# Strassen's seven block products in the second halves of a squared-ReLU MLP, with the weight sums made on GpSimd

## The diff under test

In the first three quarters of the last MLP the second half (1024 hidden x 1024 outputs, for 512 tokens) is cut into 2 x 2 blocks on both sides and made of seven block products (of 24 matmuls, one chunk each) in place of eight, by Winograd's form of Strassen's scheme. Four of the seven left factors are sums of activation blocks, made on GpSimd in this MLP and split into high and low parts by ScalarE and VectorE; four of the right factors are sums of weight blocks. GpSimd makes those during the first MLP and stores them to device memory; the stream takes them from there. VectorE adds each product's two banks to the output, the last product's to two places. The fourth quarter is as before. The load of `rc` comes after the weight sums.

```diff
+SEVEN = 3
+FFN1_AT = [FFN1_CHUNK + 11 * q for q in range(SEVEN + 1)]
+ALL_CHUNKS = FFN1_AT[SEVEN] + 8
+HALF = T // 2
+PIECES = CHUNK // T
...
+        sums_of_blocks = nc.dram_tensor("sums_of_blocks", (SEVEN, 4, P, CHUNK), F32).ap()
+        FACTORS = ((0, False), (1, False), (1, True), (0, True), (3, True), (3, False), (2, True))
+        def chunk_source(c):
+            if c < FFN1_CHUNK:
+                return weights[c][:, :size(c)]
+            q = min((c - FFN1_CHUNK) // 11, SEVEN)
+            i = c - FFN1_AT[q]
+            if q < SEVEN and i >= 4:
+                k, is_sum = FACTORS[i - 4]
+                if is_sum:
+                    return sums_of_blocks[q, k]
+                i = 4 + k
+            return weights[FFN1_CHUNK + 8 * q + i]
...
+        def blocks_of(q, t):
+            early, late = slice(t * P, (t + 1) * P), slice(HALF + t * P, HALF + (t + 1) * P)
+            def summed(i):
+                return [(S_high[:, i, k, early], S_low[:, i, k, early]) for k in range(4)]
+            return ([(AH[:, k, early], AL[:, k, early]) for k in range(4)],
+                    [(AH[:, 4 + k, early], AL[:, 4 + k, early]) for k in range(4)],
+                    [(AH[:, 4 + k, late], AL[:, 4 + k, late]) for k in range(4)],
+                    summed(0), summed(1), summed(3), summed(2))
+        SEVEN_BANKS = ((4, 5), (6, 7), (0, 1), (2, 3), (4, 5), (2, 3), (4, 5))
+        ADDED = (False, False, False, False, True, True, True)
+        def seven_pe(pe, use, c, q, done):
+            for i, banks in enumerate(SEVEN_BANKS):
+                ci = c + 4 + i
+                chunk_ready(pe, ci)
+                for t, b in enumerate(banks):
+                    u = use.next(b)
+                    if u > 1:
+                        pe.wait_ge(S(f"acc_free{b}"), u - 1)
+                    for k, (xh, xl) in enumerate(blocks_of(q, t)[i]):
+                        if t == 0 and i < 2:
+                            pe.wait_ge(S("a_lo"), done + 4 * i + k + 1)
+                        if t == 0 and i == 3:
+                            pe.wait_ge(S("sums_lo"), 4 * q + k + 1)
+                        wh, wl = (w[ci % RING][:, k * T:(k + 1) * T] for w in (WH, WL))
+                        mm = pe.matmul(bank[b][:], xh, wh, start=(k == 0 and not ADDED[i]), stop=False, skip_group_check=True)
+                        if t == 0 and k == 0:
+                            mm.then_inc(S("chunk_left"), 1)
+                        pe.matmul(bank[b][:], xh, wl, start=False, stop=False, skip_group_check=True)
+                        mm = pe.matmul(bank[b][:], xl, wh, start=False, stop=(k == 3), skip_group_check=True)
+                    mm.then_inc(S(f"acc_full{b}"), 1)
+        def seven_act(act, use, c, q):
+            sums_high(act, q, 3)
+            for i, banks in enumerate(SEVEN_BANKS):
+                split_hi(act, c + 6 + i)
+                for b in banks:
+                    use.next(b)
+        def sums_high(act, q, k):
+            act.wait_ge(S("s_step"), 16 * q + 4 * k + 4)
+            nc.scalar.activation(S_high[:, :, k, :], S_both[:], ACT.Copy).then_inc(S("sums_hi"), 1)
+        def sums_low(dve, q, k):
+            dve.wait_ge(S("sums_hi"), 4 * q + k + 1)
+            nc.vector.tensor_tensor(S_low[:, :, k, :], S_both[:], S_high[:, :, k, :], ALU.subtract).then_inc(S("sums_lo"), 1)
+        ADDENDS = (((0, 0, 1),), ((0, 0, 1),), ((1, 0, -1),), ((1, 1, 1),), ((0, 1, 1),), ((0, 1, 1),), ((1, 0, 1), (1, 1, 1)))
+        added = {}
+        def seven_dve(dve, use, c, q):
+            sums_low(dve, q, 3)
+            for i, banks in enumerate(SEVEN_BANKS):
+                split_lo(dve, c + 6 + i)
+                for t, b in enumerate(banks):
+                    u = use.next(b)
+                    dve.wait_ge(S(f"acc_full{b}"), u)
+                    for tokens, outputs, sign in ADDENDS[i]:
+                        to = fT[:, 2 * tokens + t, outputs * T:(outputs + 1) * T]
+                        last = added.get((tokens, outputs, t))
+                        added[tokens, outputs, t] = b, u
+                        if last:
+                            dve.wait_ge(S(f"acc_free{last[0]}"), last[1])
+                        if not last:
+                            ins = nc.vector.tensor_scalar(to, bank[b][:], float(sign), None, ALU.mult)
+                        else:
+                            ins = nc.vector.tensor_tensor(to, to, bank[b][:], ALU.add if sign > 0 else ALU.subtract)
+                    ins.then_inc(S(f"acc_free{b}"), 1)
+        def activation_sums(pool):
+            for q in range(SEVEN):
+                for k in range(4):
+                    n = 4 * q + k
+                    pool.wait_ge(S("a_square"), 8 * QUARTERS + 8 * q + 4 + k + 1)
+                    if n:
+                        pool.wait_ge(S("sums_lo"), n)
+                    a11, a21 = first_squared[:, k, 0:HALF], first_squared[:, k, HALF:T]
+                    a12, a22 = squared[:, k % 2, 0:HALF], squared[:, k % 2, HALF:T]
+                    nc.gpsimd.tensor_tensor(S_both[:, 0, :], a21, a22, ALU.add).then_inc(S("s_step"), 1)
+                    nc.gpsimd.tensor_tensor(S_both[:, 2, :], a11, a21, ALU.subtract).then_inc(S("s_step"), 1)
+                    pool.wait_ge(S("s_step"), 4 * n + 1)
+                    nc.gpsimd.tensor_tensor(S_both[:, 1, :], S_both[:, 0, :], a11, ALU.subtract).then_inc(S("s_step"), 1)
+                    pool.wait_ge(S("s_step"), 4 * n + 3)
+                    nc.gpsimd.tensor_tensor(S_both[:, 3, :], a12, S_both[:, 1, :], ALU.subtract).then_inc(S("s_step"), 1)
+        def weight_sums(pool):
+            pieces = [(q, slice(j * T, (j + 1) * T)) for q in range(SEVEN) for j in range(PIECES)]
+            def load(n):
+                q, cols = pieces[n]
+                if n >= 2:
+                    pool.wait_ge(S("sums_stored"), 16 * (n - 1))
+                at = FFN1_CHUNK + 8 * q + 4
+                pool.dma_start(block[n % 2][:], weights[at:at + 4, :, cols].rearrange("k p c -> p k c")
+                               ).then_inc(S(f"block_loaded{n % 2}"), 16)
+            load(0)
+            for n, (q, cols) in enumerate(pieces):
+                if n + 1 < len(pieces):
+                    load(n + 1)
+                pool.wait_ge(S(f"block_loaded{n % 2}"), n // 2 * 16 + 16)
+                b11, b21, b12, b22 = (block[n % 2][:, i, :] for i in range(4))
+                nc.gpsimd.tensor_tensor(b11, b12, b11, ALU.subtract).then_inc(S("sum_step"), 1)
+                pool.wait_ge(S("sum_step"), 4 * n + 1)
+                nc.gpsimd.tensor_tensor(b12, b22, b12, ALU.subtract).then_inc(S("sum_step"), 1)
+                pool.wait_ge(S("sum_step"), 4 * n + 2)
+                nc.gpsimd.tensor_tensor(b22, b22, b11, ALU.subtract).then_inc(S("sum_step"), 1)
+                pool.wait_ge(S("sum_step"), 4 * n + 3)
+                nc.gpsimd.tensor_tensor(b21, b22, b21, ALU.subtract).then_inc(S("sum_step"), 1)
+                pool.wait_ge(S("sum_step"), 4 * n + 4)
+                pool.dma_start(sums_of_blocks[q, :, :, cols].rearrange("k p c -> p k c"), block[n % 2][:]
+                               ).then_inc(S("sums_stored"), 16)
+            pool.wait_ge(S("sums_stored"), 16 * len(pieces))
...
+                    if q < SEVEN:
+                        seven_pe(pe, use, c, q, done)
+                    else:
+                        out_by_token_pe(pe, use, c, done)
...
+                        n = HALF if layer and q < SEVEN and j < 4 else T
+                        nc.scalar.activation(AH[:, j, :n], relu[:, j % 2, :n], ACT.Square).then_inc(S("a_hi"), 1)
...
+                    if layer and q < SEVEN and j > 4:
+                        sums_high(act, q, j - 5)
+                if layer and q < SEVEN:
+                    seven_act(act, use, c, q)
+                elif layer:
+                    out_by_token_act(act, use, c, q)
             if not layer:
...
+                        n, square = T, squared[:, j % 2, :]
+                        if layer and q < SEVEN and j < 4:
+                            n, square = HALF, first_squared[:, j, :]
+                        if layer and q + j // 6:
+                            dve.wait_ge(S("s_step"), 16 * min(q, SEVEN) + (4 * (j - 5) if j >= 6 and q < SEVEN else 0))
+                        nc.vector.tensor_tensor(square, relu[:, j % 2, :], relu[:, j % 2, :], ALU.mult).then_inc(S("a_square"), 1)
                         dve.wait_ge(S("a_square"), done + j + 1)
                         dve.wait_ge(S("a_hi"), done + j + 1)
-                        nc.vector.tensor_tensor(AL[:, j, :], squared[:, j % 2, :], AH[:, j, :],
-                                                ALU.subtract).then_inc(S("a_lo"), 1)
+                        nc.vector.tensor_tensor(AL[:, j, :n], square[:, :n], AH[:, j, :n], ALU.subtract).then_inc(S("a_lo"), 1)
...
+                        split_lo(dve, c + j // 2 + 2)
+                    if layer and q < SEVEN and j > 4:
```

(89 more changed lines are left out.)

## The program it belongs to

```python
def sq_relu_mlp(x, w_in, w_out):        # w_in 1024 x 4096, w_out 4096 x 1024
    return jnp.square(jax.nn.relu(x @ w_in)) @ w_out

for layer in range(2):
    hn = rms_norm(h, norm_mix_pre[layer])
    m = mixer_ab(hn, ...) if layer % 2 == 0 else mixer_ret(hn, ...)
    h = h + rms_norm(m, norm_mix_post[layer])
    f = sq_relu_mlp(rms_norm(h, norm_ffn_pre[layer]), ffn_w_in[layer], ffn_w_out[layer])
    h = h + rms_norm(f, norm_ffn_post[layer])
```

## The kernel as it stood

| | |
|---|---|
| time, median of 3 runs | 1487.45 us (1484.16 to 1488.33) |
| time of the profiled execution | 1489.23 us |
| its span | 1487.4 us |
| TensorE (PE) busy | 1451.0 us, 98% |
| VectorE (DVE) busy | 827.5 us, 56% |
| ScalarE (ACT) busy | 509.6 us, 34% |
| GpSimd (POOL) busy | 68.9 us, 5% |
| granted TensorE clock, mean | 0.985 |
| chain that ended last | PE 93%, DVE 4%, ACT 1% |
| memory read, written | 122.10 MB, 2.10 MB |

### Profiler output for the unedited kernel

The page is one execution under the profiler, slowest core; times in us unless marked ns, Lnnn a source line. Parts: engine busy times, 40 slices in busy tenths (PEclk is TensorE's granted clock), DMA queues, the critical chain, the costliest instruction groups (busy, mean ns, idle before and its releaser), DMA issues.

```text
span 1487.4 us, 21897 instructions
## 1 busy us (share of the span) xinstructions
PE 1451.0 (98%) x9722; PEld 1196.1 (80%) x9722; DVE 827.5 (56%) x1038; ACT 509.6 (34%) x590; POOL 68.9 (5%) x65
## 2 busy tenths in 40 slices
PE   9999999998999999998999999999998999999997
PEld 6777787777888888887888888888887888888886
DVE  7758686767645354444746454454437545254455
ACT  7545454533312122223344332423433313122222
POOL 0000000013000000001200000000013000000000
PEclk9989999998999999998999999999998999999999
DMA  5202120102323232231222122122121322323221
GB/s 186 72 18 77 31 77 32 72 30 87 126 87 111 85 109 89 89 109 64 86 77 85 57 96 103 58 91 107 57 85 55 130 85 89 110 85 113 85 98 72
DMA packets 19726, 125.61 MB, mean 84 GB/s; under 512 B 2288, under 2 KB 2288, under 8 KB 5808
## 3 DMA queue, kind: packets, MB, share of 16 engines
q1 hardware_dynamic: 19088, 121.29, 22.9%
q0 software_dynamic: 544, 2.91, 0.6%
HBM read 122.10 MB, written 2.10 MB: 83 GB/s over the span
## 4 chain that ended last, share of the span: by engine, by line
PE 93%; DVE 4%; ACT 1%; issue 1%; POOL 0%; DVEq 0%; POOLq 0%
PE bank L342 21%; PE bank L345 20%; PE bank L348 20%; PE bank L546 4%; PE bank L543 4%; PE bank L547 4%; PE bank L1481 2%; PE bank L1478 2%; PE bank L1475 2%; PE bank L793 2%; PE bank L356 1%; PE bank L800 1%; PE bank L1511 1%; PE bank L1510 1%; PE bank L1509 1%
## 5 line engine op out<-in xcount | busy, mean ns | idle before, releaser
L342 PE MATMUL bank<-XH,WH 128*128 128x512 f32 x944 | 379.1, 402 | 14.7 <-DVE XL L435 12.6
L345 PE MATMUL bank<-XL,WH 128*128 128x512 f32 x944 | 370.6, 393 | 0.0
L348 PE MATMUL bank<-XH,WL 128*128 128x512 f32 x944 | 370.6, 393 | 0.0
L315 DVE TENSOR_TENSOR WL<-raw,WH 128x2048 fp32r<-128x2048 f32 (+1 forms) x111 | 249.7, 2251 | 177.4 <-ACT WH L309 177.4
L309 ACT ACTIVATE WH<-raw 128x2048 fp32r<-128x2048 f32 (+1 forms) x111 | 208.2, 1877 | 277.5 <-DMA raw<-weights 277.5
L342 PEld LDWEIGHTS bank<-XH,WH 128*128 128x128 f32 x944 | 179.5, 190 | 59.5 <-issue 20.3
L345 PEld LDWEIGHTS bank<-XL,WH 128*128 128x128 f32 x944 | 179.7, 190 | 37.9 <-issue 1.9
L348 PEld LDWEIGHTS bank<-XH,WL 128*128 128x128 f32 x944 | 179.1, 190 | 38.4
L659 ACT ACTIVATE AH<-relu 128x512 fp32r<-128x512 f32 x64 | 40.5, 633 | 250.0 <-DVE relu L684 250.0
L684 DVE SCALAR_TENSOR_TENSOR relu<-bank,rB 128x512 f32<-128x512 f32 x64 | 44.2, 690 | 100.0 <-PE bank L348 100.0
L342 PE MATMUL bank<-AH,WH 128*128 128x512 f32 x256 | 99.6, 389 | 0.0
(11 more groups left out here) (329 smaller groups left out, 2037.3 us busy)
## 6 DMA issues: line engine op xcount, KB each, us to landing
raw<-weights SPq DMA_DIRECT2D x107, 1024.0 KB, 4.8
raw<-weights SPq DMA_DIRECT2D x8, 512.0 KB, 4.9
h<-x_fm SPq DMA_DIRECT2D x4, 512.0 KB, 8.1
out_tm<-hT SPq DMA_DIRECT2D x8, 256.0 KB, 2.1
rc<-ret_const POOLq DMA_DIRECT2D x1, 1536.0 KB, 6.9
pp<-pairs POOLq DMA_DIRECT2D x4, 199.0 KB, 4.3
cst<-const SPq DMA_DIRECT2D x1, 641.0 KB, 12.0
gain_row<-last_gain POOLq DMA_DIRECT2D x1, 512.0 KB, 3.5
```

The source lines that it names most:

```text
L315: nc.vector.tensor_tensor(WL[i][:, :n], raw[i][:, :n], WH[i][:, :n], ALU.subtract).then_inc(S("w_lo"), 1)
L342: mm = pe.matmul(bank[b][:], wh, xh, start=(k == 0), stop=False)
L345: mm = pe.matmul(bank[b][:], wh, xl, start=False, stop=False)
L348: mm = pe.matmul(bank[b][:], wl, xh, start=False, stop=(k == len(xs) - 1))
```

## Expected

TensorE was taken to bound the kernel in the last MLP. 1487.45 us, less 16.3 for dropped matmuls, plus 13.2 for waits and 0.6 for weight sums, gave 1485 us, range 1476 to 1492.

## Timing with the edit

Change in run time: +1.3%.

The changed kernel takes 1507.86 us (median of 4 runs, 1503.5 to 1511.31), against 1486.73 us of the kernel before (4 runs): a ratio of 1.0132, 95% interval 1.011 to 1.0153. It is slower by 21.1 us; 1485 us was forecast, with a range to 1492. The profiled execution took 1503.5 us, span 1501.7 us, the fastest of the four.

A forecast was written before the change was run, and what follows sets the result against it.

The forecast's parts named there:

- the sums in series: Last MLP, each quarter: four tiles share one buffer, 2.9 us of GpSimd sums a tile, delaying the third product's block.
- the third tile's unit: Last MLP: the count starts at the end of matmul unit 6; GpSimd sums the third tile to 10.0 us.
- GpSimd's undisturbed row: Last MLP: profile row of 1.29 us for a GpSimd operation, halved to about 0.7 us per 256-column sum.
- the likeliest case: Whole kernel: within 0.3% of before, chance 0.53, 1485 us predicted, with no term for a lower TensorE clock.
- the strongest way to the other side: Last MLP: GpSimd at 1.56 us, TensorE losing clock after waits, about 7 us each, 1493 us; chance of slower 0.14.

## Looking back

### Why the prediction was wrong

**The main cause.** The seven products do give back their 16.3 us, but TensorE now waits ahead of the third product of each quarter, 8.3, 5.05 and 5.06 us in the trace, until the low part of that product's weight block is made, and runs at the lower clock behind each wait. The block stands on ScalarE behind the last of four tiles of activation sums, which pass one after another through GpSimd, ScalarE and VectorE. With GpSimd's sums cut to 16 of 256 columns in all but the first tile, and all else as in the change, the waits fell to 4.2, 0.4 and 0.4 us and the time to 1487.5 us, from 1505.8 of the changed kernel beside it. These 18.3 us are all of the loss there, since the kernel before took 1487.8. Without the weight sums, and with the activation sums as they are, the kernel still took 1503.8 us, 17.2 more than the kernel before beside it.

**That TensorE bounds the last MLP, and that 72 matmuls fewer are worth 16.3 us.** Right. Matmuls started every 0.2266 us before and after. With the short sums the last MLP took 333.3 us against 339.2: 16.3 us less, and 10.3 us more lost in the waits and the clock that remain (339.2 - 16.3 + 10.3 = 333.2).

**That the wait stands ahead of the third product, for a block held up by the sums in series.** Right, in place and in mechanism: the chain that ended last runs through exactly these steps. When only the order was changed, the block's two parts ahead of the last sums', the waits there were 3.1, 0 and 0 us and the time was 1494.7 us; the wait left over moved to the fourth product, 2.1 us in each quarter.

**That this wait is 4.4 us in each quarter, 13.2 in all.** This step failed in size; it measured 18.4 us, and 3.9 of the 5.2 us between lie in the first quarter. The prediction counted from the third tile's unit on and put every tile of sums at 2.9 us, 0.7 us an operation, from half the width of GpSimd's undisturbed row. In the second and third quarters that is where the chain begins, and the count came within 0.7 us: the third tile's sums took 3.8 us, two operations of them 1.2 us each beside VectorE's square and low part, and the fourth tile's 2.9. The first quarter isn't like the others. Its first four units end together and VectorE falls behind, so the sums of all four tiles lie on the chain, and they took 6.0, 5.9, 3.8 and 2.9 us. What stretched them were VectorE's operations: the same operation on GpSimd took 0.74 us alone and 2.78 us beside a split, while VectorE's squares and low parts rose from 0.69 to as much as 1.12 us. VectorE in turn stood waiting for the sums, and TensorE waited 2.8 us for an activation tile in the first quarter, which the prediction left out; with the short sums that wait was 0.2 us. It left out a wait of 1.2 us for a bank too, which the short sums left at 1.0.

**That the clock costs nothing in the likeliest case.** This step failed as well. The lower clock was named in the strongest way to the other side, with 7 us a quarter for the waits and 1493 us in all; any slowdown over 0.3% had a chance of 0.14. Behind every wait of 5 us and more TensorE's granted clock stood near its lower level: 7, 12 and 11 matmuls began 0.35 to 0.59 us apart in place of 0.23, 6.4 us in all (one such stretch of 5.7 us had a granted clock of 0.53). Behind the wait of 2.8 us it stayed up. This agrees with the Trainium skill (TensorE: Matmul & The Clock Gate, "What's actually happening"), which has the clock go to half when the engine was idle and back once it is busy; its two levels, 1.2 and 2.4 GHz, are those of the trace.

**That the weight sums cost 0 to 1 us.** Wrong in size where they stand alone. Added to the kernel before and nothing else, they cost 7.3 us (1495.2 against 1487.8), and their transfers without the operations 4.1 us. They did end well inside the first MLP, as was said, but on the way they slowed VectorE, whose low parts took 1.00 us on the mean in place of 0.69, and made the weight chunks land later, so that TensorE waited 1.5 to 3.8 us for an activation tile in the first quarter. With the slow matmuls behind it this wait cost 1.8 to 7.0 us in five traces. In the changed kernel leaving the weight sums out saved 0.8 to 3.9 us against the kernel before beside it, which the noise doesn't part from nothing. Where the rest of the 7.3 us lies stays open.

**What the sum should have been.** In the last MLP, 16.3 us less and 29.8 more: 18.9 for the block waits, 4.3 for the two small waits, 6.4 for the lower clock, 0.2 in single matmuls. That is 13.5 us where the prediction had 3.1 less, and the two traces differ there by 13.7. The medians differ by 21.1; the profiled run after was the fastest of its four and the profiled run before was 2.5 us above its median, and what the other runs lost besides isn't shown by a trace. Those after ran at a mean clock of 0.973 to 0.976, the profiled one at 0.982.

### What to carry to other kernels

Work that is taken off the bound engine is paid for where its replacements meet a queue in order: look at what stands ahead of the next thing that the bound engine needs, and put that first (here this gave back 11.1 us of 18.0). A helper on an idle engine is to be costed beside the work that it will overlap, not from its undisturbed row (0.74 us became 2.78), and a wait of some 5 us on TensorE is to be counted with the slow matmuls behind it (here 1.6 to 2.6 us more each). Strassen's scheme shortens each block's time, here from 10.8 to 5.4 us, and so the slack of everything that feeds it. A stretch that differs from the others, as the first quarter does, needs a count of its own.

### What the runs showed of the hardware

- GpSimd and VectorE held each other up in both directions: a sum of 0.74 us on GpSimd took 2.78 us beside a split on VectorE, and an operation of 0.69 us on VectorE took up to 1.12 us in the last MLP and, in the first, 1.67 us in the changed kernel's trace and 2.49 in that with the short sums.
- The matmuls at the lower clock behind a wait didn't grow with the wait: 7 behind one of 8.3 us, 12 and 11 behind two of 5.05 us. With the block's parts put first, a wait of 2.1 us left the granted clock at 1.00 in the second quarter and the same wait was followed by 9 matmuls at 0.54 in the third.
- Transfers that GpSimd issues, without a single operation beside them, went with weight chunks that landed in 6.6 us in place of 4.8 (median of four, 362 to 400 us) and cost the kernel 4.1 us, of which the trace shows 1.2 at a wait for an activation tile.
